# Decay product made beside the gates, and one meta-token product for two heads

## The diff under test

The product that gives the decay minus one is made three steps apart beside the gates (p = 35 + 3n) and written to `sqT`, and ScalarE makes the decay in place of `eT` there; the root then overwrites `sqT`. The gain takes its factor from the finished decay. The roots come at p = 57 and 59 in place of 60 to 62, the steps of the recurrence begin at p = 58 in place of 62, and their later parts are spaced further.

`Vm` gets 48 rows: the even heads' V lies in rows 0 to 15, the odd heads' in rows 32 to 47, and the rest is zero. The odd heads' part is put there by a DMA from `Vodd`, in the queue of the weight loads. GpSimd writes the meta tokens' probabilities of two heads into one tile `PP`, TensorE transposes it with two transposes per pair of heads, VectorE copies 48 rows once per pair, and one product of 48 rows by 128 columns adds the meta tokens' part to both heads.

```diff
 
 SHARED = {
     "routing": ("best", "struck", "next", "places", "cand", "code", "indices", "gsub", "posf", "gsum", "ginv", "onehot", "code1", "code2"),
-    "smallsums": ("lz", "lseries", "gateconsts", "pad", "e1", "cosr", "krot", "ksum", "masks"),
+    "smallsums": ("lz", "lseries", "gateconsts", "pad", "e1", "cosr", "krot", "ksum", "masks", "mzero"),
     "conv_v": ("c1", "c2", "xr", "convl", "xal"),
     "spectrum_v": ("gin", "taken", "gated", "spec", "specl", "specpv"),
     "consts_v": ("bgc", "mean", "dist", "slope", "Fl", "consts", "qscale", "eB", "ev"),
...
         rbc = sb(p1, "rbc1", [128, 272])
         csE = sb(p1, "csE", [128, 256])
         csO = sb(p1, "csO", [128, 256])
-        Vm = sb(p1, "Vm", [16, 1024])
+
+        Vm = sb(p1, "Vm", [48, 1024])
         V0 = sb(p1, "V0", [128, 1024])
         V1 = sb(p1, "V1", [128, 1024])
         scr = sb(p1, "scr", [128, 1760])
...
         rkbc = sb(p1, "rkbc", [128, 272])
         krep = sb(p1, "krep", [128, 272])
         PT = [sb(p1, "PT%d" % i, [128, 384]) for i in range(2)]
-        PM = [sb(p1, "PM%d" % i, [16, 256]) for i in range(2)]
+        PM = [sb(p1, "PM%d" % i, [48, 256]) for i in range(2)]
         pr = ExitStack()
         thT = sb(pr, "thT", [128, 8, 272])
         eX = sb(pr, "eX", [128, 8, 276])
...
         sink = sb(pa, "sink", [128, 272])
         pa.close()
         sqT = sb(pr, "sqT", [128, 8, 272])
+        Vodd = sb(pr, "Vodd", [16, 8, 64])
+        PP = [sb(pr, "PP%d" % i, [128, 2, 48]) for i in range(2)]
         pr.close()
         sb(p1, "skip5", [128, 40])
         OA = Input(sb(p1, "OA", [128, 2, 2112], F32R))
...
             return ceil4(uq_end(h)) + step
 
         SCORE, HMAX, HEXP, HMUL, HTR, HCP, HPV, HOH, HOL = 1, 2, 3, 4, 6, 7, 9, 10, 11
-        REC = [31, 32, 33, 34, 36, 37, 38, 39]
+        REC = [58, 60, 62, 64, 66, 68, 70, 72]
+        YLOW = [72, 74, 76, 78, 80, 82, 84, 86]
 
         three, two = ((0, 16), (16, 128), (144, 128)), ((0, 128), (128, 128))
 
...
                         e.transpose(x[:, 0:128], pb_[:, 16:144], ident[:, :])
                         e.transpose(x[:, 128:256], pb_[:, 160:288], ident[:, :])
                         e.transpose(x[:, 256:384], pb_[:, 288:416], ident[:, :]).then_inc(*sig("ptr", h))
-                        q.wait_ge(*(at("pmcp", h - 1) if h else at("sr", 4)))
-                        e.transpose(y[0:16, 0:128], pb_[:, 0:16], ident[:, :])
-                        e.transpose(y[0:16, 128:256], pb_[:, 144:160], ident[:, :]).then_inc(*sig("pmtr", h))
+                        if h % 2:
+                            q.wait_ge(*(at("pmcp", h - 2) if h > 1 else at("sr", 4)))
+                            e.transpose(y[0:48, 0:128], PP[h // 2 % 2][:, 0, :], ident[:, :])
+                            e.transpose(y[0:48, 128:256], PP[h // 2 % 2][:, 1, :], ident[:, :]).then_inc(*sig("pmtr", h))
                     if p == head_at(h, HPV):
                         o, c = ps[7][r:r + 64, 0:256], slice(h * 64, h * 64 + 64)
                         q.wait_ge(*at("vout", 5))
                         q.wait_ge(*at("ptcp", h))
-                        q.wait_ge(*at("pmcp", h))
                         if h % 2 == 0:
                             q.wait_ge(*(at("oal", h // 2 - 1) if h else at("sr", 5)))
-                        mm(o, Vm[:, c], PM[h % 2][:, :], True)
-                        mm(o, V0[:, c], PT[h % 2][:, 0:256], False)
-                        mm(ps[7][r:r + 64, 128:256], V1[:, c], PT[h % 2][:, 256:384], False).then_inc(*sig("pv", h))
+                        mm(o, V0[:, c], PT[h % 2][:, 0:256], True)
+                        last = mm(ps[7][r:r + 64, 128:256], V1[:, c], PT[h % 2][:, 256:384], False)
+                        if h % 2:
+                            q.wait_ge(*at("vodd"))
+                            q.wait_ge(*at("pmcp", h))
+                            last = mm(ps[7][:, 0:256], Vm[:, h * 64 - 64:h * 64 + 64], PM[h // 2 % 2][:, :], False)
+                        last.then_inc(*sig("pv", h))
 
             def head_tile(*a):
                 if at_tile[0] % 4 == 0:
...
                     e.tensor_tensor(sink[:, :], ps[3][:, 0:272], sink[:, :], ALU.mult).then_inc(*sig("krot", 1))
                     q.wait_ge(*at("krot", 1))
                     e.tensor_tensor(krep[:, :], krep[:, :], sink[:, :], ALU.add).then_inc(*sig("ksum"))
+                if p == 26:
+                    q.wait_ge(*at("ksum"))
+                    e.memset(Vm[:, :], 0.0)
+                    e.memset(PP[0][:, :, :], 0.0)
+                    e.memset(PP[1][:, :, :], 0.0).then_inc(*sig("mzero"))
                 if p in (26, 28, 30):
                     low_rank("qg", (p - 26) // 2, in_banks((p - 26) // 2 + 4), 256, cqh, cql)
                 if p == 32:
...
 
             def recurrence(p):
                 for n in range(8):
-                    if p == 2 * REC[n]:
+                    if p == 35 + 3 * n:
+                        q.wait_ge(*at("texp", n))
+                        e.scalar_tensor_tensor(sqT[:, n, :], eT[:, n, :], 1.0, thT[:, n, :], ALU.add, ALU.mult).then_inc(*sig("rec2", n))
+                    if p == REC[n]:
                         q.wait_ge(*at("sqrt", n // 2))
+                        q.wait_ge(*at("decay", n))
                         e.scalar_tensor_tensor(sqT[:, n, :], eT[:, n, :], 1.0, sqT[:, n, :], ALU.add, ALU.mult).then_inc(*sig("rec1", n))
-                        e.scalar_tensor_tensor(thT[:, n, :], eT[:, n, :], 1.0, thT[:, n, :], ALU.add, ALU.mult).then_inc(*sig("rec2", n))
-                    if p == 2 * REC[n] + 2:
+                    if p == REC[n] + 2:
                         q.wait_ge(*at("decay", n))
                         q.wait_ge(*at("gain", n))
                         e.tensor_tensor_scan(thT[:, n, :], eT[:, n, :], cT[:, n, :], 0.0, ALU.mult, ALU.add).then_inc(*sig("scan", n))
...
                         e.tensor_tensor(Qb[h % 2], ps[b][:, 0:256], (csE, csO)[h % 2][:, :], ALU.mult).then_inc(*sig("query", h))
                     if p == ceil4(mate_end(h)) and h < 8:
                         q.wait_ge(*at("in", 7, 31 + h))
-                        q.wait_ge(*at("yinl", h))
+                        q.wait_ge(*at("yout", h))
                         e.tensor_tensor(sigA[:, h, :], ps[b2][:, 0:256], rbc[:, 16:272], ALU.mult).then_inc(*sig("mate", h))
                     if p == ceil4(mate_end(h)) and h >= 8:
                         m = h - 8
...
                     if p == head_at(h, HMUL):
                         q.wait_ge(*at("pexp", h))
                         e.reciprocal(rinv[:, 2 * h:2 * h + 2], rsum[:, 2 * h:2 * h + 2]).then_inc(*sig("rinv", h))
-                    if p == head_at(h, HCP):
+                    if p == head_at(h, HCP) and h % 2:
                         q.wait_ge(*at("pmtr", h))
-                        if h >= 2:
-                            q.wait_ge(*at("pv", h - 2))
-                        e.tensor_copy(PM[h % 2][:, :], ps[6][0:16, 0:256]).then_inc(*sig("pmcp", h))
+                        if h >= 4:
+                            q.wait_ge(*at("pv", h - 4))
+                        e.tensor_copy(PM[h // 2 % 2][:, :], ps[6][0:48, 0:256]).then_inc(*sig("pmcp", h))
                     if p == head_at(h, HOL) and h % 2 == 1:
                         q.wait_ge(*at("oah", h // 2))
                         e.tensor_tensor(OA.low(h // 2), ps[7][:, 0:256], f32(OA.high(h // 2)), ALU.subtract).then_inc(*sig("oal", h // 2))
...
                 V_, rows, c = (Vm, V0, V1)[i // 2], (16, 128, 128)[i // 2], slice((i % 2) * 512, (i % 2) * 512 + 512)
                 q.wait_ge(*at("V", i))
                 q.wait_ge(*at("pow", "k"))
-                e.activation(V_[0:rows, c], ps[(4, 5, 6, 7, 0, 1)[i]][0:rows, :], AF.Copy, scale=rk[0:rows, i // 2:i // 2 + 1]).then_inc(*sig("vout", i))
+                pt, r_ = ps[(4, 5, 6, 7, 0, 1)[i]][0:rows, :], rk[0:rows, i // 2:i // 2 + 1]
+                if i >= 2:
+                    e.activation(V_[0:rows, c], pt, AF.Copy, scale=r_).then_inc(*sig("vout", i))
+                    return
+                q.wait_ge(*at("mzero"))
+                (v0, _), (p0, p1_) = ([t.rearrange("p (a b d) -> p a b d", b=2, d=64)[:, :, odd, :] for odd in range(2)] for t in (V_[0:rows, c], pt))
+                e.activation(v0, p0, AF.Copy, scale=r_)
+                e.activation(Vodd[:, 4 * i:4 * i + 4, :], p1_, AF.Copy, scale=r_).then_inc(*sig("vout", i))
 
             def root(i):
                 c = slice(2 * i, 2 * i + 2)
                 q.wait_ge(*at("texp", 7))
                 q.wait_ge(*at("ksum"))
                 q.wait_ge(*at("gr", 7))
+                q.wait_ge(*at("decay", 7))
                 e.activation(sqT[:, c, :], thT[:, c, :], AF.Sqrt, scale=-0.25).then_inc(*sig("sqrt", i))
 
             def recurrence(p):
                 if p in (58, 59):
                     values(2 * p - 114)
                     values(2 * p - 113)
-                if p in (60, 61, 62):
```

(41 more changed lines are left out.)

## What the kernel has to compute

```python
def _rg_lru(x, w_a, b_a, w_x, b_x, lam):
    ...
    log_a = RG_C * r.astype(jnp.float32) * jax.nn.log_sigmoid(lam.astype(jnp.float32))
    a = jnp.exp(log_a)
    u = jnp.sqrt(-jnp.expm1(2.0 * log_a)) * (i * x).astype(jnp.float32)
    _, h = lax.associative_scan(_lin_combine, (a, u), axis=1)
    return h.astype(x.dtype)

def _mla_attention(q_nope, q_rope, k_nope, k_rope, v):
    ...
        s = jnp.where(key_pos[None, :] <= q_pos[:, None], s, -1e30)
        p = jax.nn.softmax(s, axis=-1).astype(v.dtype)
        return jnp.einsum('bhqk,bkhd->bqhd', p, v)
```

## Where the time went without the edit

| | before |
|---|---|
| time, median of 3 runs | 2104.75 us (2103.73 to 2105.88) |
| profiled execution, its own time | 2104.3 us |
| span of that execution in the trace | 2102.5 us |
| TensorE products (PE), busy | 2066.3 us, 98% of the span |
| VectorE (DVE), busy | 1422.4 us, 68% |
| ScalarE (ACT), busy | 1151.2 us, 55% |
| GpSimd (POOL), busy | 452.3 us, 22% |
| chain of waits that ended last | PE 90%, DVE 7%, ACT 1%, issue 1% |

### One profiled run, no edit

How to read it: one execution, slowest core, us unless ns; L and a number is a source line. 1 busy time by engine, 2 the same in 40 slices (tenths; PEclk the granted TensorE clock), 3 DMA queues, 4 the chain that set the end, 5 groups by cost and what they waited for, 6 DMA issues and landing times.

```text
span 2102.5 us, 41368 instructions
## 1 busy us (share of the span) xinstructions
PE 2066.3 (98%) x17316; PEld 2021.9 (96%) x17316; DVE 1422.4 (68%) x2438; ACT 1151.2 (55%) x1943; POOL 452.3 (22%) x392
## 2 busy tenths in 40 slices
PE   9989999999999999999999999999999999999998
PEld 9988899999999999999999999899999999999998
DVE  6885466999877875555557664877656664757664
ACT  5764455544777765455446544555545544555443
POOL 2351120112888840000003001321002001112001
PEclk9999999999999999999999999999999999999999
DMA  6432344554444345555556555424554555434553
GB/s 240 166 133 103 119 165 161 181 181 174 153 154 143 141 161 201 188 193 201 188 193 218 185 191 198 146 96 180 184 199 173 189 191 191 163 138 161 186 195 121
DMA packets 53161, 359.71 MB, mean 171 GB/s; under 512 B 5937, under 2 KB 8529, under 8 KB 10353
## 3 DMA queue, kind: packets, MB, share of 16 engines
q1 hardware_dynamic: 52544, 356.43, 47.4%
q10 hardware_dynamic: 432, 0.64, 0.1%
HBM read 356.00 MB, written 1.05 MB: 170 GB/s over the span
## 4 chain that ended last, share of the span: by engine, by line
PE 90%; DVE 7%; ACT 1%; issue 1%; DMA 0%; POOL 0%; SPq 0%; ACTq 0%; DVEq 0%; POOLq 0%
PE ps L582 90%; DVE wlo L1261 3%; DVE oh L1527 1%; DVE csel L1531 1%; ACT whi L1977 1%; DMA raw<-in_w_dram 0%; DVE XC L1340 0%; DVE thT L1399 0%; DVE thT L1395 0%; DVE cT L1337 0%; PE ps L751 0%; DVE hT L1720 0%; DVE cT L1335 0%; ACT L2181 0%; POOL sm L2459 0%
## 5 line engine op out<-in xcount | busy, mean ns | idle before, releaser
L1261 DVE TENSOR_TENSOR wlo<-raw,whi 128x1024 fp32r<-128x1024 f32 x665 | 862.0, 1296 | 507.6 <-ACT whi L1977 505.8
L1977 ACT ACTIVATE whi<-raw 128x1024 fp32r<-128x1024 f32 x667 | 707.8, 1061 | 687.5 <-PE ps L582 684.7
L582 PE MATMUL ps<-XB,whi 128*128 128x256 f32 x5280 | 920.2, 279 | 6.1 <-DVE wlo L1261 3.7
L582 PEld LDWEIGHTS ps<-XB,whi 128*128 128x128 f32 x5280 | 797.9, 188 | 9.0 <-ACT coefA L2155 4.1
L582 PE MATMUL ps<-XB,wlo 128*128 128x256 f32 x2640 | 730.7, 277 | 0.0
L582 PE MATMUL ps<-XA,whi 128*128 128x256 f32 (+1 forms) x2992 | 528.0, 280 | 5.7 <-DVE wlo L1261 5.4
L582 PEld LDWEIGHTS ps<-XB,wlo 128*128 128x128 f32 x2640 | 496.8, 188 | 0.0
L582 PEld LDWEIGHTS ps<-XA,whi 128*128 128x128 f32 x2992 | 455.8, 189 | 11.6 <-issue 9.0
L582 PE MATMUL ps<-XA,wlo 128*128 128x256 f32 (+1 forms) x1496 | 415.8, 279 | 0.0
L582 PEld LDWEIGHTS ps<-XA,wlo 128*128 128x128 f32 x1496 | 282.5, 189 | 0.0
L2466 POOL TENSOR_TENSOR accA<-accA,sq 128x256 f32<-128x256 f32 x37 | 36.3, 982 | 1004.6 <-ACT sq L2245 654.7
(11 more groups left out here) (399 smaller groups left out, 2161.7 us busy)
## 6 DMA issues: line engine op xcount, KB each, us to landing
raw<-in_w_dram SPq DMA_DIRECT2D x332, 1024.0 KB, 4.8
raw<-in_w_dram SPq DMA_DIRECT2D x4, 512.0 KB, 7.2
xin<-in_xin_dram SPq DMA_DIRECT2D x4, 272.0 KB, 6.3
hT<-in_xin_dram SPq DMA_DIRECT2D x1, 1024.0 KB, 12.8
binb<-in_binb_dram SPq DMA_DIRECT2D x1, 1024.0 KB, 8.1
Fraw<-in_cst_dram SPq DMA_DIRECT2D x2, 384.0 KB, 4.8
out_dram<-hT ACTq DMA_DIRECT2D x2, 256.0 KB, 2.4
Fw<-in_cst_dram SPq DMA_DIRECT2D x1, 384.0 KB, 5.3
```

The costliest lines, as they stand in the source:

```text
L582: return e.matmul(out, lhsT, rhs, start=start, stop=True, skip_group_check=True)
L1261: e.tensor_tensor(w_lo(u), w_raw(u), f32(w_hi(u)), ALU.subtract).then_inc(*sig("lo", u))
L1977: e.activation(w_hi(u), w_raw(u), AF.Copy).then_inc(*sig("hi", u))
```

## Measured

Change in run time: -0.36%.

The changed kernel takes 2096.94 us (median of 6 runs, 2094.09 to 2099.15) against 2104.6 us (6 runs), a ratio of 0.9964 (95% interval 0.9954 to 0.9975): 7.6 us faster, by 5.3 to 9.7 us. The forecast was 2093 us in a range of 2086 to 2100.

The account below looks back on a forecast made before the run. The prediction took TensorE to bound the whole span, but VectorE to hold it up from 120 to 140 us. It summed 5.5 (idling) + 2 (clock) + 5.5 (heads) - 1 (new waits) = 12 us saved: 2093 us, range 2086 to 2100.

Parts of the forecast that it names:

- The heads: Per pair of heads one meta-token product and two transposes go from TensorE: 0.8 us, 6.3 for eight pairs, 5.5 counted.
- The recurrence: From 120 to 160 us, decay products leave VectorE and the rest starts earlier: 5.5 us of idling and 2 of clock saved.
- TensorE's idling: TensorE's missing 6.42 + 1.40 us from 120 to 160 us, waiting on VectorE's weight splits; 5.5 of 7.8 us go.
- the low clock: Mean granted clock of 0.83 from 140 to 160 us, after TensorE's idling; about 2 of its 3.4 us return.
- the busy stretch of VectorE: From 120 to 140 us VectorE is busy for all 20 us; eight decay products, 7.8 us, leave this stretch.
- the 7.5 us counted: Saving forecast for the recurrence around 120 to 160 us: 5.5 us of TensorE's idling and 2 us of low clock.
- The added work: VectorE's zeroing of two tiles and, ahead of 100 us, the moved products: 1 us of new TensorE waits allowed.
- near 2112 us: Slower case: moved products and odd heads' V load hold up weight splits or loads by more than is saved; chance 0.03.
- the 12 us counted: Whole saving forecast: 5.5 us idling, 2 us clock, 5.5 us heads, less 1 us of new waits.

## Looking back

### Why the prediction was right on the time, and wrong on the recurrence

The main cause of the measured 7.6 us (5.3 to 9.7) is the joint product of two heads with the meta tokens' V. With it alone the kernel ran at a ratio of 0.998 (0.9971 to 0.999) to the kernel before; with the recurrence part alone at 0.9998 (0.9988 to 1.0008). In the traces, from the first sums over columns to the first product with the keys, the joint product alone took off 4.9 us, the recurrence part alone 1.2 us, and both 6.4 us. The two ratios add up to 4.6 us, 3.0 us less than both parts brought together; each is known to about 2 us, so the runs leave open whether the parts help each other, and in the traces 4.9 and 1.2 us make nearly the 6.4. The last 1 us or so of the runs' difference can't be told from the 1 to 3 us by which an unchanged later stretch varied between profiles.

**The heads: right.** The prediction counted 0.8 us of TensorE per pair of heads, and 5.5 us in all, from two products of 0.57 us that become one and four transposes of 0.11 us that become two. Over the five pairs from the fifth head's score to the fifteenth's the trace went from 70.44 us (168.42 to 238.86) to 66.91 us (166.64 to 233.55): 0.71 us a pair, 5.6 us for eight. The joint product has three times the rows and twice the columns of each old one and takes 0.63 us to the next instruction against 0.57 us. The instructions of the old 16-row product average 400 ns, those of the 128-row product with V beside it, with as many moving columns, 404 ns, and those of the 48-row product 428 ns. The Trainium skill (TensorE: Matmul & The Clock Gate, Why this matters for your kernels) has a single product of 32 rows take as long as one of 128; these three lengths agree with it to 7%.

**The recurrence: the step that failed.** The prediction had 5.5 us of TensorE's idling and 2 us of the low clock come back, because 7.8 us of products leave the busy stretch of VectorE and the rest starts earlier. By the first head's score 0.41 us had come back, or about 1.2 us without the added work below. Two things were overlooked.

First, the price of the product. Only six of the eight products ran ahead of the first head's query in the old trace, and the first of these took 0.43 us. The 0.97 us or so of the others was not their own: they began while GpSimd was at work, as the product at 124.11 us did beside this instruction of GpSimd:

```profile
123.94 0.85 POOL L2511 TENSOR_TENSOR eX<-thT,grT 128x256 f32<-128x256 f32 x1 [2.13 <-DVE thT L1399]
```

With the product put back into the changed kernel it took 0.43 us, and the first score came only 0.47 us later, at 2096.92 us for the whole. VectorE and GpSimd go round one loop there: VectorE makes a factor, GpSimd multiplies it into the group's input (the gain), and VectorE's scan needs the gain. Between factor and scan VectorE does a weight split, the subtraction that makes a unit's low part. With the product out of the step the split began 0.35 us sooner, ahead of the gain in place of behind it. The split then took 1.21 in place of 1.79 us, but the gain 1.68 in place of 0.90 us, so that the scan waited 0.33 us for it, started 0.41 us later behind the eviction product ahead of it (which takes one of TensorE's products out of PSUM), and took 0.33 us longer. Of 0.35 + 0.58 us, 0.41 + 0.33 us went again, and a step fell only from 3.57 to 3.38 us. In the changed kernel's trace GpSimd's gain took 0.78 us where VectorE stood idle, and 1.68 us beside a weight split:

```profile
113.69 0.78 POOL L2538 TENSOR_TENSOR cT<-cT,sqT 128x272 f32<-128x272 f32 x1 [4.29 <-DVE sqT L1416]
...
125.22 1.68 POOL L2538 TENSOR_TENSOR cT<-cT,sqT 128x272 f32<-128x272 f32 x1 [0.99 <-DVE sqT L1416]
126.87 0.73 POOL L2542 TENSOR_TENSOR eX<-thT,grT 128x256 f32<-128x256 f32 x1
```

These are lines of GpSimd's timeline: start, length, and in brackets its idle time. The split beside the second began at 125.06 us, 0.16 us ahead of the gain, and kept its 1.21 us; the gain ended 0.63 us behind the split's end. The scan beside the third began 0.07 us behind it, took 1.25 us, where it took 0.71 us with GpSimd idle, and ended 0.59 us behind the third's end. In these rows the later of the two instructions stands until the earlier has ended. VectorE's eviction product at 126.20 us, which has one input in PSUM, kept its 0.41 us while the gain ran. The Trainium skill (GPSIMD Engine Reference, 1. Specifications) has GpSimd share its SBUF interfaces with VectorE, with contention where VectorE's instruction has two SBUF inputs; these rows agree with it, as the split and the scan have two each and the eviction product one. A kernel in which the two engines work apart was not tried.

Second, what "starts earlier" moves. VectorE works its list in order, and TensorE's first score waits for the first head's query in that list. Before the change six factors and five scans stood ahead of the query; the earlier beginning put eight of each there. Each scan with its wait and factor is 2 us (1.25 + 0.33 + 0.41). So the wait for the query stayed at 4.57 us, where it had been 4.26 us, although a step in the busy stretch was 0.7 us shorter (3.38 against 4.11 us). With only the last two groups moved behind the query the wait fell to 0.59 us and the time to 2090.45 us, 12 us under the kernel before (ratio 0.9943, 0.9926 to 0.996), with the decay product put back as well 2091.73 us. That also returned the clock: behind the long wait the granted clock was 0.67 on the mean from 141 to 148 us, so part of that stretch ran at 1.2 in place of 2.4 GHz, and 1.00 without the wait, which is 1.8 us between the first two heads. So the 2 us that the prediction put on the clock were about the right size, but not to be had while the wait stood. With every step of the recurrence but the product at its old place the first score came at 138.66 us in place of 140.78, and the trace was 2.4 us shorter up to the keys; the ratio, 0.9964 (0.9949 to 0.9978), doesn't resolve that. Against the kernel with the joint product alone, that is the move of the product, and of ScalarE's decay with it, by itself: its first score came 2.6 us sooner, about 0.43 us for each of the six products, and 3.9 us were saved up to the keys. So in these traces, one of each kernel, the move brought about half of the 7.5 us counted, and the earlier beginning took 2.4 us of it back; the ratios, 0.998 and 0.9964, don't tell the two kernels apart for certain.

**The added work: about right.** The prediction allowed 1 us. The traces show its two parts. One of TensorE's waits behind the zeroing, for a product at about 69 us, grew from 0.89 to 1.16 us, and to 1.23 to 1.25 us in the other kernels with the zeroing; without it, it was 0.90 us. The time to that product from the one behind TensorE's wait before it, at 51.3 us, grew from 17.20 to 17.54 us. The moved products brought a new wait of 0.44 us at 79.87 us, which is absent where they are put back. Together that is 0.8 us. The prediction saw room for most of the moved products between 80 and 100 us, but VectorE had only 2.59 us idle there, a third of the 7.8 us; as it came out, each took only 0.43 us, and they were spread from 76.89 to 103.58 us. The change would have been slower, near 2112 us, if these products and the load of the odd heads' V had held up the weights; the load held up nothing that the traces show, so that did not arise.

The forecast of 2093 us was 4 us too fast: heads 5.6 for 5.5, added work 0.8 for 1, and the recurrence, for which 7.5 us had been counted, about 1.6 us (the 6.4 us of the traces, less 5.6, plus 0.8). That the time lies within the range of 2086 to 2100 us is in part luck: the range was wide enough to hold a result in which 7.5 of the 12 us counted shrank to 1.6.

### What to carry to other kernels

Work taken off a busy engine is worth what the wait behind it gets shorter, so look for the instruction that the bounding engine waits for, and count what stands ahead of it in the feeding engine's own order, before and after: an earlier beginning of other work in that same list can refill the place. A length read beside a second engine at work is not the instruction's own, and in a loop over two engines a shorter half can turn into a wait for the other. Work taken off the bounding engine itself, in a stretch where it is full, came through almost whole, 5.6 of the 6.3 us that the rows gave.

### What the runs showed of the hardware that was not expected

The same instruction of VectorE or GpSimd took up to 2.3 times as long beside the other engine: the gain 0.78 and 1.68 us, the scan 0.71 and 1.25 us, the decay product 0.43 and 0.97 us. TensorE came out of a wait of 4.57 us with products of 0.63 us a pair, for about 5 us, before they took 0.40 us again; after a wait of 3.67 us there the spell was 3.4 us (139.93 to 143.33 us), and after one of 0.59 us there was none.
